# One plain group fewer ahead of the groups by seven products

**Profile.** One profiled execution on the slowest core, in us unless ns is written; L12 is line 12 of the kernel. 1 busy time (PEld: TensorE's weight loads), 2 busy tenths in 40 slices (PEclk: granted clock), 3 DMA queues, 4 the chain that ended last, 5 costly groups with the idle time before them and its releaser, 6 DMA issues.

```text
span 3076.2 us, 42866 instructions
## 1 busy us (share of the span) xinstructions
PE 3054.9 (99%) x16854; PEld 2605.5 (85%) x16854; DVE 1840.8 (60%) x2946; ACT 1323.1 (43%) x2035; POOL 374.6 (12%) x363
## 2 busy tenths in 40 slices
PE   9999999999999999999999999999999999999998
PEld 7889887788989989898877789999788877888886
DVE  6647636565856677475455557657756555564564
ACT  5425335434534445253344335435556433352332
POOL 0010104102101020011031021010301000110001
PEclk9999999999999999999999999999999999999999
DMA  6254321223726354553221226364322232334242
GB/s 212 73 155 134 134 89 69 76 82 118 210 100 183 97 154 131 151 151 127 89 76 69 76 89 187 108 178 121 114 98 88 86 100 100 100 107 154 70 135 73
DMA packets 126184, 358.59 MB, mean 117 GB/s; under 512 B 14544, under 2 KB 25168, under 8 KB 125276
## 3 DMA queue, kind: packets, MB, share of 16 engines
q1 hardware_dynamic: 105824, 319.14, 30.0%
q0 software_dynamic: 20160, 36.71, 7.0%
HBM read 353.64 MB, written 5.29 MB: 117 GB/s over the span
## 4 chain that ended last, share of the span: by engine, by line
PE 97%; DVE 1%; ACT 1%; issue 1%; DMA 0%; SPq 0%; POOL 0%; POOLq 0%; DVEq 0%; ACTq 0%
PE bank L2044 65%; PE bank L2073 13%; PE score_ps L2073 6%; PE out_ps L2073 3%; PE score_ps L2044 2%; PE out_ps L2044 1%; PE score_ps L1871 1%; PE out_ps L1904 1%; PE turn_ps L1882 1%; PE out_ps L1923 1%; PE score_ps L1913 1%; PE score_ps L1945 1%; PE score_ps L1995 0%; PE turn_ps L1891 0%; DVE w_lo L2561 0%
## 5 line engine op out<-in xcount | busy, mean ns | idle before, releaser
L2561 DVE TENSOR_TENSOR w_lo<-raw,w_hi 128x1024 fp32r<-128x1024 f32 (+1 forms) x378 | 465.7, 1233 | 603.0 <-ACT w_hi L2106 601.1
L2106 ACT ACTIVATE w_hi<-raw 128x1024 fp32r<-128x1024 f32 (+1 forms) x378 | 383.3, 1016 | 603.3 <-PE bank L2044 503.0
L2044 PE MATMUL bank<-in_hi,w_hi 128*128 128x512 f32 x1544 | 626.9, 406 | 3.2 <-DVE silu_t L2860 1.8
L2044 PE MATMUL bank<-in_hi,w_lo 128*128 128x512 f32 x1544 | 603.1, 391 | 0.0
L2044 PE MATMUL bank<-in_lo,w_hi 128*128 128x512 f32 x1544 | 602.8, 390 | 0.0
L2044 PEld LDWEIGHTS bank<-in_hi,w_hi 128*128 128x128 f32 x1544 | 290.2, 188 | 84.0 <-issue 20.9
L2044 PEld LDWEIGHTS bank<-in_hi,w_lo 128*128 128x128 f32 x1544 | 289.8, 188 | 63.2
L2044 PE MATMUL bank<-hid_hi,w_hi 128*128 128x512 f32 x872 | 339.7, 390 | 1.3 <-DVE hid_lo L2906 1.3
L2044 PE MATMUL bank<-hid_lo,w_hi 128*128 128x512 f32 x872 | 339.4, 389 | 0.0
L2044 PEld LDWEIGHTS bank<-in_lo,w_hi 128*128 128x128 f32 x1544 | 290.6, 188 | 57.5 <-issue 2.4
L2044 PE MATMUL bank<-hid_hi,w_lo 128*128 128x512 f32 x872 | 339.2, 389 | 0.0
(11 more groups left out here) (462 smaller groups left out, 6014.1 us busy)
## 6 DMA issues: line engine op xcount, KB each, us to landing
raw_more<-w_ffn_in SPq DMA_DIRECT2D x128, 512.0 KB, 5.3
raw<-w_mix SPq DMA_DIRECT2D x90, 512.0 KB, 3.2
raw<-w_ffn_out SPq DMA_DIRECT2D x80, 512.0 KB, 3.3
raw<-w_mixb SPq DMA_DIRECT2D x58, 512.0 KB, 3.3
raw_more<-w_ffn_in POOLq DMA_DIRECT2D x97, 256.0 KB, 4.4
raw<-w_ffn_in SPq DMA_DIRECT2D x47, 512.0 KB, 4.3
raw<-w_mlp_out SPq DMA_DIRECT2D x28, 512.0 KB, 3.3
raw_more<-w_ffn_in SPq DMA_DIRECT2D x42, 256.0 KB, 4.4
```

The lines of the kernel that those rows point to most:

```text
L2044: mm = pe.matmul(ps, lhs, rhs, start=first and step == 0, stop=last and step == 2, skip_group_check=True)
L2106: act.activation(w_hi[:, i % SPLIT, cut], raw_at(ld)[:, cut], ACT.Copy).then_inc(S_["hi_split"], 1)
L2561: dve.tensor_tensor(w_lo[:, i % SPLIT, cut], raw_at(ld)[:, cut], w_hi[:, i % SPLIT, cut].bitcast(F32), ALU.subtract).then_inc(S_["lo_split ...
```

**Starting point.**

- time, median of 3 runs: 3078.01 us
- the profiled execution's own time: 3077.97 us
- its span in the profile: 3076.2 us
- TensorE (PE) busy: 3054.9 us, 99%
- VectorE (DVE) busy: 1840.8 us, 60%
- ScalarE (ACT) busy: 1323.1 us, 43%
- GpSimd (POOL) busy: 374.6 us, 12%
- share of PE in the chain that ended last: 97%
- HBM read: 353.64 MB, 117 GB/s over the span

**Reference program.**

```python
def swiglu(h, w_in, w_out):            # D_FF = 2816, h is 512 x 1024
    gu = h @ w_in                      # 1024 x 5632
    a, b = gu[..., :D_FF], gu[..., D_FF:]
    return (jax.nn.silu(a) * b) @ w_out

for l in range(DEPTH):                 # DEPTH = 2
    x = x + 0.5 * swiglu(rmsnorm(x, norm_ffn1[l]), w_ffn1_in[l], w_ffn1_out[l])
    ...
    x = x + 0.5 * swiglu(rmsnorm(x, norm_ffn2[l]), w_ffn2_in[l], w_ffn2_out[l])
# and the second block's feed-forward
x = x + jnp.square(jax.nn.relu(hm @ w_mlp_in)) @ w_mlp_out
```

**Modification.** The number of plain groups ahead of the groups by seven products falls by one in the first piece of the four gated feed-forwards (8 to 7 in the first, 3 to 2 in the three others); `mlp_in` stays. The freed group is computed by seven products.

```diff
-PLAIN_FIRST = {"ffn1_in0": (8, 0), "ffn2_in0": (3, 0), "ffn1_in1": (3, 0), "ffn2_in1": (3, 0), "mlp_in": (3, 0, 0)}
+PLAIN_FIRST = {"ffn1_in0": (7, 0), "ffn2_in0": (2, 0), "ffn1_in1": (2, 0), "ffn2_in1": (2, 0), "mlp_in": (3, 0, 0)}
 PLAIN_LAST = {"mlp_in": 2}
 FORM_DELAY = {"ffn1_in0": (9, 16 * 6)}
```

**Predicted.** TensorE was taken to bound the kernel, its products being 97% of the chain that ended last. From 3078.0 us, 3.7 saved and 5.7 of added waits gave 3080.0 us, range 3074 to 3087 us.

**After the run.** The edit hardly moved the run time (+0.16%).

The kernel after takes 3082.81 us (median; 3082.36 to 3084.06) against 3078.02 us before: 4.8 us or 0.16% more, ratio 1.0016 with a 95% interval of 1.0009 to 1.0022.

A forecast was written before the change was run, and what follows sets the result against it.

The forecast's parts named there:

- The saving: Each plain group (11.0 us) exchanged for one by seven products (10.1 us) saves 0.9 us; four save 3.7 us.
- Which feed-forwards lose: First feed-forward: forms end a beat before, no wait; the three going from three plain groups to two wait 1.9 us each.
- The wait for the copy: In three feed-forwards, the second product waits for ScalarE's copy behind two form roundings: 1.9 us each, 5.7 us for three.
- the sum: Whole kernel: 3078.0 less 3.7 saved plus 5.7 waited gives 3080.0 us.
- within 0.2%: Whole kernel: time stays within 0.2% of the kernel before, chance 0.73.
- The other side: In the three feed-forwards, VectorE and ScalarE reach the forms and copy early enough; the whole saving stays, 3074.3 us.
- Loads: Weight loads don't look like the limit, as the first group's blocks come earlier in the queue too; no size given.

**Why the prediction was right, and where its sum was short.**

**The main cause.** The change saves TensorE time and gives more than that back in waits, because in three feed-forwards the groups by seven products now start while VectorE and ScalarE are still making and splitting the sums of the input that they use. With that work cut to an eighth in all feed-forwards but the first (the products then read the plain input in place of the sums, and are as many and as wide), and all else as in the changed kernel, the time falls from 3082.81 to 3073.01 us and every new wait is gone; with the same cut and the old number of plain groups it is 3076.39 us. So the change is worth 3.4 us where that work is out of the way, and costs 4.8 us where it isn't.

**The saving.** It was put at 0.9 us an exchange, 3.7 us for four, from 48 matmuls of 512 columns against 84 of 256. Measured, by the two kernels with the small sums: 3.4 us in time, and by the chain of work that ended last 0.8 us in each of the three short feed-forwards. A little less than forecast.

**Which feed-forwards lose.** The forecast was that the first one, whose sums end a beat before its products, gains, and the three short ones lose. So it is: the first one gains 0.8 us; with the change made in the first alone the kernel took 3076.91 us, and in the full change each of the three others is 2.0 us longer than before.

**The wait for the copy.** The forecast was 1.9 us in each of the three: ScalarE rounds the last two sums before it copies the first product out, and the second product needs that copy. The mechanism is right. In the second feed-forward the copy ended 28.8 us after its first loads were issued (785.77 - 756.96), against 29.0 forecast (786.4 - 757.44). Part of the delay came earlier, as the first product waited 0.70 us for a bank that VectorE evicted late, and 1.24 us were left for the copy: 1.94 together, and 1.97 in the fourth. In the third it was 2.81 (1.58 and 1.23), since a wait for a late eviction of VectorE, listed with 0.77 us, was there before the change already; the prediction took the products around the change to follow each other without a gap. With that bank wait taken away by using another bank, the gap before the second product was 2.01 us. With the rounding of the last two sums one beat later, the wait for the copy went and the kernel took 3080.28 us.

**The step that failed: the sum stopped at this one wait.** It took the rest of the start for undisturbed. But VectorE was busy for 11.01 of the 12 us from 780 to 792 us, and with the roundings one beat later for all 12.00. The split of a later weight block came late too and cost another 0.65 us. VectorE's one pause, 0.99 us, lies just before this split: it waits for ScalarE to round that block, and ScalarE had sat idle for 2.42 us until VectorE, done with the last two sums, made what comes ahead of it. Every restart cost about 0.1 us more. With the kernel after against the same kernel with the small sums, the loss is 3.0 us in the second and fourth feed-forward, where the forecast had 1.9; in the third it is 3.9 us, but there 0.8 us of waiting was in the kernel before already. The forecast for three was 5.7 us; the loss against a kernel without the waits is 9.9 (3.0 + 3.9 + 3.0). The kernel before, by the same cut, lost 1.5 us to waits and smaller things (3077.89 to 3076.39; 1.4 by the chain, 1.1 of it in the third feed-forward). The net of 9.9 - 1.5 - 3.4 is 5.0 us, and 4.8 are measured. The forecast had a net loss of 2.0 us (5.7 - 3.7), less than half of that; its range and its "within 0.2%" held because they are wide: the range spans 13 us, and 0.2% are 6.2 us to either side.

**The other side.** The way in which nothing would be lost (3074.3 us) needed VectorE and ScalarE to get to these items early enough, because a plain group's splits and eviction fall away. They did not: 1 us in 12 was all the idle time that VectorE had there, spent waiting for ScalarE, and the work on the sums alone is eight items of 1.2 us each. The kernel with the small sums shows the time that this way would have had, 3073.01 us.

**Loads.** That weight blocks are not the limit was right: no product of a feed-forward waits for a load, and with the small sums the DMA engines are as busy (280 GB/s in that stretch) and nothing waits.

**What to carry to other kernels.**

When preparatory work is hidden under a stretch of the busiest engine, that stretch can be shortened only to the point where the helping engines have no slack left, and the place to read this is their timeline at that point, not their share of the whole span: VectorE is busy 60% over all and 92% there. Follow every item that the first uses need through the helpers' queues, not just the last one; taking one wait away by order or by another buffer can hand it to the next.

**What the runs showed of the hardware.**

One longer gap cost more than two short ones of about the same sum. With gaps of 0.70 and 1.24 us in the second feed-forward, and of 1.58 and 1.23 us in the third, the granted clock stayed at 1.00. With the first wait taken away by using another bank, the one gap of 2.01 us in the second feed-forward was followed by 3.6 us at 0.53, the lower level of 1.2 GHz. In the third and the fourth the gaps were 2.92 and 2.01 us, the clock stayed at 1.00 for about 1 us behind them, and then it was 0.50 for 3.3 and 3.4 us. The lower clock cost 1.6 us in the second, so that this kernel was slower, 3084.28 us, than the one with both gaps, 3082.81.

The idle time that the profile lists before a matmul is shorter than the time lost: 1.08 us were listed where the distance of two starts was 1.36 instead of 0.12, 1.24 lost. The matmul before the gap is shown for 0.28 us though the next one can start after 0.12. The Trainium skill says in "Perfetto Trace Analysis", section "Tensor Engine Instruction (MATMUL, LD_WEIGHTS)", that a matmul's end in a profile is computed, not observed; these rows fit that. The first matmul after a gap took 0.2 us to the next one in place of 0.12.
